# Sums of squares of three head norms as two passes over a rounded part and its remainder

**Profiler page.** One profiled execution on the slowest core, in us unless ns is written; L12 is line 12 of the kernel. 1 busy time (PEld: TensorE's weight loads), 2 busy tenths in 40 slices (PEclk: granted clock), 3 DMA queues, 4 the chain that ended last, 5 costly groups with the idle time before them and its releaser, 6 DMA issues.

```text
span 1304.2 us, 29822 instructions
## 1 busy us (share of the span) xinstructions
PE 1275.9 (98%) x13030; PEld 1161.2 (89%) x13030; DVE 969.1 (74%) x1519; ACT 745.5 (57%) x1007; POOL 27.6 (2%) x63
## 2 busy tenths in 40 slices
PE   7999999999999999999999998999999999999998
PEld 6999899899899999999988778888889998988887
DVE  5878766647687888887867987899788675896543
ACT  6767344455564556555455237777336884778431
POOL 0000000000000000000000000000000000000000
PEclk9999999999999999999999998999999999999999
DMA  8453344535376555664332226488884432675551
GB/s 307 165 189 130 135 160 163 182 143 218 140 279 228 195 214 208 216 218 183 109 151 99 98 88 261 174 321 323 297 313 162 162 130 98 226 259 196 194 191 65
DMA packets 34946, 247.51 MB, mean 190 GB/s; under 512 B 3904, under 2 KB 3904, under 8 KB 5504
## 3 DMA queue, kind: packets, MB, share of 16 engines
q1 hardware_dynamic: 29104, 204.96, 43.1%
q0 software_dynamic: 5712, 40.63, 8.6%
HBM read 244.53 MB, written 1.05 MB: 188 GB/s over the span
## 4 chain that ended last, share of the span: by engine, by line
PE 87%; DVE 6%; ACT 4%; issue 2%; DMA 1%; SPq 0%; DVEq 0%; ACTq 0%
PE PS L509 17%; PE PS L425 10%; PE PS L426 9%; PE PS L427 9%; PE PS L510 9%; PE PS L526 5%; DVE WL L613 2%; ACT WH L600 2%; PE PS L441 2%; PE PS L443 2%; PE PS L442 2%; PE PS L1067 2%; PE PS L508 1%; PE PS L999 1%; PE PS L554 1%
## 5 line engine op out<-in xcount | busy, mean ns | idle before, releaser
L613 DVE TENSOR_TENSOR WL<-RAW,WH 128x2048 fp32r<-128x2048 f32 x169 | 386.8, 2290 | 111.6 <-ACT WH L600 108.1
L600 ACT ACTIVATE WH<-RAW 128x2048 fp32r<-128x2048 f32 x169 | 322.6, 1909 | 152.3 <-PE PS L510 66.3
L425 PE MATMUL PS<-XW,WH 128*128 128x256 f32 x976 | 286.6, 294 | 1.5 <-DVE WL L613 1.5
L426 PE MATMUL PS<-XW,WH 128*128 128x256 f32 x976 | 277.7, 284 | 2.0 <-issue 2.0
L427 PE MATMUL PS<-XW,WL 128*128 128x256 f32 x976 | 277.6, 284 | 0.0
L425 PEld LDWEIGHTS PS<-XW,WH 128*128 128x128 f32 x976 | 188.3, 193 | 5.9 <-DVE WL L613 1.9
L427 PEld LDWEIGHTS PS<-XW,WL 128*128 128x128 f32 x976 | 188.6, 193 | 2.1 <-issue 2.1
L426 PEld LDWEIGHTS PS<-XW,WH 128*128 128x128 f32 x976 | 188.9, 194 | 0.1
L509 PE MATMUL PS<-XW,WH 128*128 128x512 f32 x392 | 141.0, 398 | 0.3
L509 PE MATMUL PS<-YW,WH 128*128 128x512 f32 x368 | 129.9, 395 | 0.0
L305 DVE SCALAR_TENSOR_TENSOR BIG<-BIG,C 128x256 f32<-128x256 f32 (+2 forms) x232 | 103.0, 505 | 15.5 <-ACT BIG L1430 7.4
(11 more groups left out here) (421 smaller groups left out, 2486.9 us busy)
## 6 DMA issues: line engine op xcount, KB each, us to landing
RAW<-wst SPq DMA_DIRECT2D x191, 1024.0 KB, 4.8
BIG<-wad POOLq DMA_DIRECT2D x38, 1024.0 KB, 5.0
X<-xT SPq DMA_DIRECT2D x2, 512.0 KB, 4.9
RAW<-wst SPq DMA_DIRECT2D x2, 512.0 KB, 6.9
outT<-X SPq DMA_DIRECT2D x4, 256.0 KB, 4.3
K<-cst SPq DMA_DIRECT2D x1, 608.0 KB
CB<-crow SPq DMA_DIRECT2D x1, 512.0 KB
BIG<-pT POOLq DMA_DIRECT2D x2, 256.0 KB, 3.7
```

Of the source, the lines that this page charges most:

```text
L425: pe.matmul(o, h, hl[0][:, k0 + k, :], start=(k == 0), stop=False)
L426: pe.matmul(o, h, hl[1][:, k0 + k, :], start=False, stop=False)
L600: ac.activation(WH[p % NS][:, :], RAW[u % NR][:, :], ACT.Copy).then_inc(S.hi.tick(p), 1)
L613: ve.tensor_tensor(WL[p % NS][:, :], RAW[u % NR][:, :], WH[p % NS][:, :].bitcast(f32), ALU.subtract).then_inc(S.lo.tick(p), 1)
```

**Timings so far.**

- median of 3 runs: 1306.36 us (1305.83 to 1307.51)
- span of the profiled execution: 1304.2 us
- TensorE matmul busy: 1275.9 us (98%)
- VectorE busy: 969.1 us (74%)
- ScalarE busy: 745.5 us (57%)
- chain that ended last, by engine: PE 87%, DVE 6%, ACT 4%, issue 2%, DMA 1%

**Task.**

```python
def l2_normalize(x):                      # delta rule: q and k, 8 heads of 128
    return x * lax.rsqrt(jnp.sum(jnp.square(x), axis=-1, keepdims=True) + 1e-6)

def rms_norm(x, g):                       # heads of the delta rule (8 x 128) and of the recurrence (16 x 128)
    return x * lax.rsqrt(jnp.mean(jnp.square(x), axis=-1, keepdims=True) + 1e-5) * g

def rms_norm_2(x, g):                     # attention: q and k, 16 heads of 64
    return x * lax.rsqrt(jnp.mean(x * x, axis=-1, keepdims=True) + 1e-6) * g
...
x = layer 0: conv + gated delta rule;  x = layer 1: hgrn2 recurrence
x = layer 2: conformer conv + MLP;     x = layer 3: attention + MLP
```

**Change tried.** The squares stay. ScalarE makes a rounded copy of them, VectorE the remainder, and TensorE multiplies ones in fp32r by each of the two, 512 columns at a time, into the same bank. The tiles YH and YL serve as their place in the delta rule and the attention, HSH and HSL in the recurrence (HSQ moves to column 15360). The ones are copied once to an fp32r tile (ONE), and the attention's block matrix of ones at its first use (ONE64). The waits move: TensorE waits for the remainder instead of the squares.

```diff
+        ONE = sb("ONE", [128, 128], fr)
...
-        HR, HSQ = view(8704, 2, T), view(9216, 2, T)
+        HR, HSQ = view(8704, 2, T), view(15360, 2, T)
+        HSH, HSL = HX[9216][:, 0, :, :], HX[9216][:, 1, :, :]
...
 # TensorE, delta rule's q and k (g = 0, 1; w = 0, 1)
-                pe.wait_ge(*S.l2.ac("sq", g, w))
-                for m in range(4):
...
-                    t = pe.matmul(PS[b][:, (m % 2) * T:(m % 2 + 1) * T], cs("ones"), sq[:, m, :], start=True, stop=True)
+                pe.wait_ge(*S.gate.ac("one"))
+                pe.wait_ge(*S.l2.ve("low", g, w))
+                for i in range(2):
+                    b = GB[g][i]
+                    vacate(pe, b, "l2", g, w)
+                    pe_square_sum(pe, b, ONE[:, :], 8 + 4 * g + 2 * i).then_inc(S.l2.pe.tick(g, w, i), 1)
...
+        def pe_square_sum(pe, b, ones, a):
+
+            pe.matmul(two(b), ones, YH[:, a:a + 2, :], start=True, stop=False)
+            return pe.matmul(two(b), ones, YL[:, a:a + 2, :], start=False, stop=True)
...
         def pe_hg_norm(pe, hp):
-            pe.wait_ge(*S.bank[6]("o", hp))
+            pe.wait_ge(*S.hg.ve("sql", hp))
             vacate(pe, 7, "hn", hp)
-            for m in range(2):
-                t = pe.matmul(PS[7][:, m * T:(m + 1) * T], cs("ones"), HSQ[:, m, :], start=True, stop=True)
+            pe.matmul(two(7), ONE[:, :], HSH, start=True, stop=False)
+            t = pe.matmul(two(7), ONE[:, :], HSL, start=False, stop=True)
...
 # ScalarE: behind each square (delta rule; the head norm and the attention are alike)
                 ac.activation(sq, QKV[:, j:j + 4, :], ACT.Square).then_inc(S.l2.ac.tick("sq", g, w), 1)
+                ac.wait_ge(*own("ac"))
+                ac.activation(YH[:, 8 + 4 * g:12 + 4 * g, :], sq, ACT.Copy).then_inc(S.l2.ac.tick("hi", g, w), 1)
...
             ac.activation(HSQ, two(6), ACT.Square).then_inc(S.bank[6].tick("o", hp, on="ac"), 1)
+            ac.wait_ge(*own("ac"))
+            ac.activation(HSH, HSQ, ACT.Copy).then_inc(S.hg.ac.tick("sqh", hp), 1)
...
 # ScalarE, attention, n = 0
+                ac.wait_ge(*S.late("in"))
+                ac.activation(ONE64, ones64, ACT.Copy).then_inc(S.att.ac.tick("one"), 1)
...
 # VectorE
+        def ve_square_low(ve, ready, sq, a):
+
+            n = sq.shape[1]
+            ve.wait_ge(*ready)
+            return ve.tensor_tensor(YL[:, a:a + n, :], sq, YH[:, a:a + n, :].bitcast(f32), ALU.subtract)
...
                 src, rs = QKV[:, j:j + 4, :], view(6144 + 4096 * g + 2048 * w + 1024, 4, T)
+                ve_square_low(ve, S.l2.ac("hi", g, w), view(6144 + 4096 * g + 2048 * w, 4, T), 8 + 4 * g).then_inc(S.l2.ve.tick("low", g, w), 1)
                 yield
...
+        def ve_hg_square_low(ve, hp):
+            ve.wait_ge(*S.hg.ac("sqh", hp))
+            ve.tensor_tensor(HSL, HSQ, HSH.bitcast(f32), ALU.subtract).then_inc(S.hg.ve.tick("sql", hp), 1)
...
+                    if hp and lv == 0:
+                        ve_hg_square_low(ve, hp - 1)
...
         def ve_att(ve, n, done):
             rs, src = NRT, AQ[:, 4 * n:4 * n + 4, :]
+            ve_square_low(ve, S.att.ac("hi", n), NSQ, 8).then_inc(S.att.ve.tick("low", n), 1)
             yield
```

More of the change, by code:

```diff
@@ L384, in program @@
         NSQ, NRT = view(10240, 4, T), view(11264, 4, T)
-        ones64, dist = LATE[:, 0:128], LATE[:, 128:512]
+        ones64, dist, ONE64 = LATE[:, 0:128], LATE[:, 128:512], HX[15360][:, 0, 0, 0:128]
         SCB = [view(768 * i, 2, 384) for i in range(2)]
@@ L770, in pe_group @@
                 yield
-                sq = view(6144 + 4096 * g + 2048 * w, 4, T)
-                pe.wait_ge(*S.l2.ac("sq", g, w))
-                for m in range(4):
-                    b = GB[g][m // 2]
-                    if m % 2 == 0:
-                        vacate(pe, b, "l2", g, w)
-                    t = pe.matmul(PS[b][:, (m % 2) * T:(m % 2 + 1) * T], cs("ones"), sq[:, m, :], start=True, stop=True)
-                    if m % 2:
-                        t.then_inc(S.l2.pe.tick(g, w, m // 2), 1)
+                pe.wait_ge(*S.gate.ac("one"))
[4 more added lines that the diff above has]
+                    pe_square_sum(pe, b, ONE[:, :], 8 + 4 * g + 2 * i).then_inc(S.l2.pe.tick(g, w, i), 1)
                 yield
@@ L889, in pe_head_sums @@
         def pe_head_sums(pe, g):
-            SQ = view(6144 + 4096 * g, 4, T)
-            pe.wait_ge(*S.head.ac("sq", g))
+            pe.wait_ge(*S.head.ve("low", g))
             for m in range(0, 4, 2):
@@ L894, in pe_head_sums @@
                 vacate(pe, b, "head", g)
-                for i in range(2):
-                    t = pe.matmul(PS[b][:, i * T:(i + 1) * T], cs("ones"), SQ[:, m + i, :], start=True, stop=True)
-                t.then_inc(S.head.pe.tick(g, m), 1)
+                pe_square_sum(pe, b, ONE[:, :], 8 + 4 * g + m).then_inc(S.head.pe.tick(g, m), 1)
+        def pe_square_sum(pe, b, ones, a):
+            pe.matmul(two(b), ones, YH[:, a:a + 2, :], start=True, stop=False)
+            return pe.matmul(two(b), ones, YL[:, a:a + 2, :], start=False, stop=True)
         def pe_sum(pe, L):
@@ L1135, in pe_att @@
         def pe_att(pe, n, done):
-            sq = NSQ
             yield
-            pe.wait_ge(*S.att.ac("sq", n))
-            if n == 0:
-                pe.wait_ge(*S.late("in"))
+            pe.wait_ge(*S.att.ve("low", n))
             for m in range(0, 4, 2):
@@ L1143, in pe_att @@
                 vacate(pe, b, "sum", n)
-                for i in range(2):
-                    t = pe.matmul(PS[b][:, i * T:(i + 1) * T], ones64, sq[:, m + i, :], start=True, stop=True)
-                t.then_inc(S.att.pe.tick("sum", n, m), 1)
+                pe_square_sum(pe, b, ONE64, 8 + m).then_inc(S.att.pe.tick("sum", n, m), 1)
             yield
@@ L1417, in ac_group @@
             ac.activation(view(6144 + 4096 * g, 4, T), OT[:, 4 * g:4 * g + 4, :], ACT.Square).then_inc(S.head.ac.tick("sq", g), 1)
+            ac.wait_ge(*own("ac"))
+            ac.activation(YH[:, 8 + 4 * g:12 + 4 * g, :], view(6144 + 4096 * g, 4, T), ACT.Copy).then_inc(S.head.ac.tick("hi", g), 1)
             yield
@@ L1783, in ac_att @@
                 ac.wait_ge(*S.att.pe("sum", n - 1, 2))
+            else:
+                ac.wait_ge(*S.late("in"))
+                ac.activation(ONE64, ones64, ACT.Copy).then_inc(S.att.ac.tick("one"), 1)
             ac.activation(sq, src, ACT.Square).then_inc(S.att.ac.tick("sq", n), 1)
+            ac.wait_ge(*own("ac"))
+            ac.activation(YH[:, 8:12, :], sq, ACT.Copy).then_inc(S.att.ac.tick("hi", n), 1)
             yield
@@ L1842, in scalar_program @@
             ac.activation(CB1[:, :], CB1[:, :], ACT.Silu).then_inc(S.gate.ac.tick("cond"), 1)
+            ac.activation(ONE[:, :], cs("ones"), ACT.Copy).then_inc(S.gate.ac.tick("one"), 1)
             for n in range(12):
@@ L2139, in ve_group @@
                 yield
+            ve_square_low(ve, S.head.ac("hi", g), view(6144 + 4096 * g, 4, T), 8 + 4 * g).then_inc(S.head.ve.tick("low", g), 1)
             yield
@@ L2387, in ve_hgrn @@
             next(nxt)
+            ve_hg_square_low(ve, 7)
             ve_mods(ve, 0)
```

**After the run.** Slower: a run takes 1.3% more time than it did.

The changed kernel takes 1322.74 us (median of 4 runs, 1321.35 to 1324.31) against 1306.93 us for the kernel before in the same comparison: ratio 1.0128, 95% interval 1.0106 to 1.0149. It is slower, by about 16 us, where about 6.5 us faster was forecast.

What follows compares the result with a forecast made beforehand. The prediction took TensorE to bound the kernel: 11.3 us of matmuls saved, less 2.3 (attention's first sum), 2 (delta rule's k) and 0.5 (other attention groups), gave 6.5 us saved, 1300.0 us, range 1296.5 to 1303.8 us.

Steps and rivals of the forecast that it cites:

- TensorE bounds the kernel wherever the change acts: All changed norms: sums lie on the chain that ended last; in the recurrence TensorE is busy 217.6 of 220 us.
- Each eight fp32 matmuls save 1.6 us, 11.3 us in all: Delta rule, head norm, recurrence, attention: eight fp32 matmuls of 3.45 us become passes of 1.84 us, seven lots.
- VectorE has room for the recurrence's subtractions: Recurrence: VectorE, busy 183.2 of 220 us, can take eight added subtractions of 0.6 us.
- Half products cover the copy and the subtraction there: Recurrence and head norm: half products ahead of the sums on TensorE hide the added copy and subtraction.
- About 1 us of waiting for the keys and 1 us behind it: Delta rule's k: TensorE waits 1 us for copies and subtractions, and VectorE's later work costs 1 us more.
- way to the other side: Delta rule: VectorE blocked behind ScalarE's copies; TensorE waits 3 us more at each of four q/k steps, 1312 us; slower: 0.03.
- The attention's first sum waits 2.3 us, the others 0.5 us in all: Attention: TensorE stands about 2.3 us at the first sums; the other groups may lose 0.5 us together.

**Why the prediction was wrong.**

**The main cause.** The change made the kernel 16 us slower because at the steps around these norms VectorE arrives no earlier than TensorE, and the change put 18 subtractions, and ScalarE's copies that they wait for, ahead of them in programs that run in order. With TensorE's fp32 sums and their waits left as they were and only the copies and subtractions added, the kernel took 1316.1 us, 1.0079 of the kernel before: about 10 us of the loss. The remaining 6 us go with TensorE waiting for the remainder, most of them at a single place: moving the recurrence's last subtraction ahead of one weight remainder took the ratio from 1.0128 to 1.0084, and everything behind it came 5.5 us sooner. These times hold the clock in them: about half of the 16 us is not standing still but work at the lower granted clock, as the table further down shows.

**"TensorE bounds the kernel wherever the change acts."** This step failed first. It was read from TensorE's busy share of 98% and its place on the chain that ended last. With the sums cut to one rounded pass and no work added, 28 x (0.86 - 0.23) = 17.6 us of matmuls less, the kernel took 1305.6 us, 0.9992 of the kernel before (0.9975 to 1.0009). TensorE came earlier and then waited 3.8 us for VectorE's scaling of the keys and 0.4 us at level 5 of each of six pairs of heads; in all it was without work for 36.3 us of the trace, against 28.3 in the kernel before. Its mean granted clock was 0.988 over ten runs, against 0.992 over twenty, which is an estimated 6 us more lost. These two take 14 of the 17.6 us; some 3 us stay unexplained. Two engines arrived together at these steps. A chain of waits names only the one that came last, by however little: in the kernel before, VectorE's first scaling of the keys ended about 116.8 us and TensorE's products of them began at 117.1. The Trainium skill, "Perfetto Trace Analysis", section "Identifying the Most-Contended Engine", advises to find the engine of the highest occupancy and work on it first, and warns that matmul busy time is a poor measure of headroom for TensorE. The measurements here bear out the warning and not the advice: TensorE, the fullest engine by matmul time and by weight loads (98% and 89% of the span), got 17.6 us less to do, and the kernel gained at most 0.25% by the interval.

**"Each eight fp32 matmuls save 1.6 us, 11.3 us in all."** The price of a pass was right (0.23 us in the trace after), and so was the number of seven lots of eight, though q and k have one lot each and not the two that it names. The sum counted it as time of the kernel. It is only that where TensorE neither waits next nor comes back to a lower clock. The delta rule's head norm was nearly such a place: there about 0.8 of the 1.6 us came through.

**"VectorE has room for the recurrence's subtractions."** Wrong. The room was an average, 183 of 220 us. VectorE works from level 0 to level 5 of a pair of heads with no idle time, in the kernel before too, and its free time comes behind. The 0.69 us just ahead of that stretch, together with TensorE coming 0.4 us sooner, made a wait of about 0.9 us ahead of level 5 in six pairs, 5.2 us in all. The stage lost 4.5 us where a gain of about 3 was counted.

**"Half products cover the copy and the subtraction there."** Wrong for the last pair. The prediction let the products that stand ahead of a sum on TensorE hide the added work. The subtraction is 0.6 us, but it stood behind a weight remainder that had to wait for ScalarE's split: 1.9 + 2.3 us. TensorE stood for 3.7 us and then ran passes at 0.21 instead of 0.12 us. The prediction priced the new instruction by its duration and not by what stands before it in its engine's program.

**"About 1 us of waiting for the keys and 1 us behind it."** Too small. The mechanism was the one forecast, VectorE held behind ScalarE's copy with the second scaling and the decays behind it, but the wait was 4.8 us. The sum took VectorE's delay at the sums alone (1 us) and a round 1 us for the rest; what counts is the delay at the scaling of the keys, 121.1 instead of 117, set against a TensorE that would have come earlier. With the q and k norms alone put back to fp32 the kernel took 1315.6 us, 7.1 us less than the changed one, and TensorE had no wait for the keys; the granted clock has a part in that, so the norms' own share is between about 3 us (the difference at the full clock) and 7 us. This was in kind the prediction's "way to the other side", VectorE late behind ScalarE's copies, priced there at 1312 us by waits in four steps; being slower at all was given a chance of 3%. One long wait came, not four, and the loss that took the kernel past 1312 us was in the recurrence and at its end, which that way did not name.

**"The attention's first sum waits 2.3 us, the others 0.5 us in all."** Right in kind: the first sum waited 2.4 us, and there were about 0.5 us at each of the other three groups, 3.9 us in all against the 2.8 counted. Two of the seven lots of 1.6 us were to be won here, so a gain of 0.4 us was forecast for the attention, and it lost 1.6 us.

**Left out: the clock.** The sum has no term for it. Time lost to the lower clock is estimated here for each kernel as the mean over its runs of span x (1 - mean granted clock); what is left of the span is its time at the full clock.

| kernel | runs | TensorE without work in the trace, us | mean granted clock | lost to the lower clock, us | span at the full clock, us |
|---|---|---|---|---|---|
| before | 20 | 28.3 | 0.992 | 9.8 | 1294.2 |
| changed | 4 | 46.9 | 0.986 | 18.2 | 1302.8 |
| copies and subtractions beside fp32 sums | 5 | 35.3 | 0.990 | 12.6 | 1302.0 |
| squares rounded, one pass, nothing added | 10 | 36.3 | 0.988 | 15.8 | 1287.6 |
| squares, rounded copy, one pass | 10 | 40.4 | 0.988 | 15.4 | 1291.2 |
| changed, last subtraction moved | 4 | 44.0 | 0.987 | 17.1 | 1299.1 |
| changed, q and k norms in fp32 | 4 | 40.0 | 0.989 | 14.8 | 1299.8 |

So the changed kernel is 8.6 us longer at the full clock and loses 8.4 us more to the clock. The kernels in which all sums are fp32 lose 10 to 13 us, all those with shorter sums 15 to 18, also the two that leave out the subtraction. In the trace of the changed kernel two of the low stretches follow waits of 4.8 and 3.7 us directly; one, at 107 us, follows no wait. Why the others fall where they do isn't settled, nor is it shown what in the shorter sums brings more of them: two traces with the same program up to the end of the delta rule reached the first layer's mean at 341.4 and 344.5 us.

**What to carry to other kernels.**

When two engines feed a step by turns, find out by how much each comes ahead of the other before you sell time on one to buy it on the other: look at the end of the other engine's last instruction before the step, not at who is named by the chain. Price a new instruction by its place in its engine's program, with all that stands ahead of it there, and look for the back-to-back stretch it joins rather than the busy share of the stage. Where TensorE's time is cut in front of a step that another engine completes, expect a wait, and behind a wait of some microseconds a stretch at half clock. Before a difference of a few microseconds between two traces is given a cause, compare the mean granted clock over all runs of both.

**What the runs showed of the hardware that was not expected.**

Taking work from TensorE can lower its granted clock by enough to eat a good part of the gain. With the sums at a quarter of their time and nothing added, the mean granted clock was 0.988 over ten runs (0.985 to 0.991) against 0.992 over twenty (0.987 to 0.996), an estimated 6 us more lost. At the full clock that kernel would be 6.6 us shorter than the one before; as measured the two are the same.

The spread between runs of one kernel is nearly all clock. Twenty runs of the kernel before have spans from 1300.3 to 1309.6 us, but their product with the mean granted clock lies between 1292.6 and 1295.8 us.
